# Modulation vectors of two layers: 4 of 24 weight chunks ahead of layer 0, 20 between its projection tiles, on four column tiles

## The edit

1. Only chunks 0 to 3 (layer 0's `sh1` and `sc1`) are multiplied in the prelude. SP issues them at once, without waiting for the constants. The other 20 are read one at a time into one buffer `LATE` (in `ROWS`), each when the one before has been used (`late_used`), and PE multiplies them in layer 0: behind mms(0), mms(2), mms(4) and `late_v(0)` of each of PA's 4 iterations, behind mms(0) and mms(2) of KV and of QP.
2. A chunk is multiplied on four column tiles of 32: the stationary operand is `SC[:, k, :]` widened to 32 columns (2 used, 30 zero), the moving one 128 columns of the chunk. The result is 128 partitions x 128 columns in one bank; DVE adds it to `MODR` (`add_mod`), which holds the rows of both layers as 24 chunks on partitions 0, 1, 32, 33, ... DVE folds no chunk any more; `SEL` and `FOLD` are gone.
3. `mod_columns(l)` is 4 transposes of 128 x 128 in place of 48 of 2 x 128. Layer 1's is moved from behind stage A to behind PA's loop, its DVE part too.
4. The store to `mod_d` and `rows_c(., 0)` move from ACT's queue to SP's, behind the last chunk and ahead of `w_out(0)` and `experts(0)`.
5. ACT issues `ctx`, `x` and rope when chunk 1 has landed, not when 8 chunks have been used. DVE first zeroes half of `ROWS` (`rows_zero`), and ACT's loads of `b_mod` (4 DMAs) wait for that.

```diff
@@ sync @@
+            for u in range(FIRST):
+                sp.dma_start(WM[u], mod_chunk(u)).then_inc(S(f"wmod_loaded{u}"), 16)
+            def late(first, end):
+                for n in range(first, end):
+                    if n:
+                        sp.wait_ge(S("late_used"), n)
+                    sp.dma_start(LATE, mod_chunk(FIRST + n)).then_inc(S("late_loaded"), 16)
...
+            for i in range(PA.iters):
+                PA.wait(sp, "w_free", i + 1)
+                for dst, start in ((0, 0), (128, 512), (256, 1024)):
+                    sp.dma_start(WC[i % 2][...], we[...]).then_inc(PA.s(f"w_loaded{i % 2}"), 16)
+                if i:
+                    late(4 * i - 3 if i > 1 else 0, 4 * i + 1)
+            late(13, 15)
             sp.wait_ge(S("a0_w_free"), 5)
             sp.dma_start(WC[0][:, :, 0:256], we[:, :, 2048:2304]).then_inc(S("kv_loaded"), 16)
+            late(15, 17)
             sp.wait_ge(S("a0_w_free"), 6)
             for h in range(8):
                 sp.dma_start(WQ[...], ...)
+            late(17, NLATE)
+            sp.wait_ge(S("mod_added"), NLATE + FIRST)
...
+            rows_c(sp, 0)
             w_out(0, ...)
@@ tensor @@
+            def mod_rows(bank, w):
+                for k in range(KT):
+                    for j in range(4):
+                        last = mm(PB[32 * j:32 * (j + 1), bank, 0:P], SC[:, k, :], w[:, k, P * j:P * (j + 1)], start=k == 0, stop=k == KT - 1)
+                return last
+            def late_mod(n):
+                pe.wait_ge(S("late_loaded"), (n + 1) * 16)
+                pe.wait_ge(S("mod_added"), n + FIRST)
+                mod_rows(0, LATE).then_inc(S("late_used"), 1)
...
                 for t in range(NT):
                     mms(t)
+                    if t in LATE_AT[:len(late)]:
+                        late_mod(late[LATE_AT.index(t)])
                     if t:
                         trans(t - 1)
                 if ph is PA:
                     late_v(0, range(3))
+                if len(late) > len(LATE_AT):
+                    late_mod(late[-1])
                 trans(NT - 1)
@@ scalar @@
-            act.wait_ge(S("wmod_used"), 8)
+            act.wait_ge(S("wmod_loaded1"), 16)
...
-            rows_c(act, 0)
@@ vector @@
             def a_body(i):
                 for t in range(NT):
                     rope(PA, i, t, 0, 4, False)
+                    if t in LATE_AT:
+                        late_add(i * 4 + LATE_AT.index(t))
+                late_add(i * 4 + 3)
                 attention(PA, i, lambda i, s: i * P)
```

More of the change, by code:

```diff
@@ L330, in _, with mod_chunk @@
         def _(sp):
[L331 to L347, removed]
+            def mod_chunk(g):
+                return A["w_mod"][g // 12].rearrange("(k p) n -> p k n", p=P)[:, :, 512 * (g % 12):512 * (g % 12 + 1)]
+            for u in range(FIRST):
[5 more added lines that the diff above has]
+                    sp.dma_start(LATE, mod_chunk(FIRST + n)).then_inc(S("late_loaded"), 16)
             def head_weights(ph, src, parts, cols):
@@ L484, in stage_a, with project_rows @@
                     pe.wait_ge(S("hTd"), NT)
-            def project_rows(ph, i, w, width, trs):
+            def project_rows(ph, i, w, width, trs, late):
                 def mms(t):
@@ L1393, in _ @@
[L1393 to L1399 removed]
+            ve.wait_ge(S("bmod_loaded"), 64)
+            scales = MODR.rearrange("p (s c) n -> p s c n", s=4)[:, :, 2:4, :]
@@ new lines, in _ @@
+            mod_columns(0, 4).then_inc(S("mod_ready"), 1)
+            ve.wait_ge(S("mod_ready"), 1)
+            for n in range(NT):
+                m = m_of(n)
+                ve.wait_ge(S("xT"), n + 1)
+                for k in range(4, KT):
+                    last = v.tensor_scalar(HT[:, k, P * n:P * (n + 1)], PB[:, 2 * (n % 2) + 1, P * (k - 4):P * (k - 3)],
+                                           MT[:, 0, m, 8 + k:9 + k], MT[:, 0, m, k:k + 1], ALU.mult, ALU.add)
+                last.then_inc(S("hTd"), 1)
@@ new lines, in late_add, with next_columns @@
+            def late_add(n):
+                ve.wait_ge(S("late_used"), n + 1)
+                add_mod(n + FIRST, 0).then_inc(S("mod_added"), 1)
+            def next_columns():
+                ve.wait_ge(S("lnt"), 1)
+                st.then(mod_columns(1, 2))
+                for m in range(2):
+                    shift, scale = MT[:, 1, m, 0:KT], MT[:, 1, m, KT:2 * KT]
+                    st.then(v.tensor_tensor(LNT2[:, m, :], LNT[:, 1, :], scale, ALU.mult))
+                    st.did(v.tensor_tensor(shift, shift, LNT2[:, m, :], ALU.add))
+                    last = v.tensor_tensor(scale, scale, LNT[:, 0, :], ALU.mult)
+                    if m == 0:
+                        st.then(last)
+                last.then_inc(S("mod_ready"), 1)
@@ L1808, in _ @@
             loop(PA, NT * 3 + NT * 2, a_body)
-            for t in range(NT):
-                rope(KV, 0, t, 2, 2, True)
-            ve.wait_ge(S("kv_rope"), NT)
-            for t in range(NT):
-                rope(QP, 0, t, 1, 8, True)
+            next_columns()
+            for ph, tab, groups, late in ((KV, 2, 2, (16, 17)), (QP, 1, 8, (18, 19))):
+                for t in range(NT):
+                    rope(ph, 0, t, tab, groups, True)
+                    if t in LATE_AT[:2]:
+                        late_add(late[LATE_AT.index(t)])
+                if ph is KV:
+                    ve.wait_ge(S("kv_rope"), NT)
             loop(PBB, 12, b_body)
```

136 lines of the change are left out of this document (48 added, 88 removed).

## What the kernel has to compute

```python
s_c, s_cc = silu(c), silu(c_ctx)
for l in range(2):
    mod   = s_c  @ w_mod[l] + b_mod[l]      # 1024 x 6144, 25 MB a layer
    mod_c = s_cc @ w_mod[l] + b_mod[l]
    sh1, sc1, g1, sh2, sc2, g2 = split(mod, 6)       # the same for mod_c
    h_l = x * (1 + sc1) + sh1;  h_c = ctx * (1 + csc1) + csh1
    mix_l, mix_c = even_mixer(...) if l == 0 else odd_mixer(...)
    x = layer_norm(ALPHA * x + g1 * mix_l, ...)      # the same for ctx
    y = hier_moe(x * (1 + sc2) + sh2, ...)           # 32 experts
    x = layer_norm(ALPHA * x + g2 * y, ...)
```

## Baseline

| | before |
|---|---|
| median of 3 runs | 2551.03 us (2548.14 to 2554.03) |
| the profiled execution | 2553.03 us, its span 2551.3 us |
| PE busy | 2241.8 us (88%) |
| PEld / DVE / ACT / POOL busy | 1214.0 / 740.0 / 478.0 / 380.5 us |
| granted TensorE clock, mean | 0.942 of full speed |
| DMA | 546 MB, 214 GB/s over the span |
| chain that ended last | PE 83%, DVE 6%, issue 3%, DMA 3%, ACT 3% |

### Profiler output for the unedited kernel

One profiled execution on the slowest core, in us unless ns is written; L12 is line 12 of the kernel. 1 busy time (PEld: TensorE's weight loads), 2 busy tenths in 40 slices (PEclk: granted clock), 3 DMA queues, 4 the chain that ended last, 5 costly groups with the idle time before them and its releaser, 6 DMA issues.

```text
span 2551.3 us, 40264 instructions
## 1 busy us (share of the span) xinstructions
PE 2241.8 (88%) x15695; PEld 1214.0 (48%) x15695; DVE 740.0 (29%) x1763; ACT 478.0 (19%) x1127; POOL 380.5 (15%) x505
## 2 busy tenths in 40 slices
PE   7798888877994999999997499999977999999991
PEld 1136777455553444444442277777643444444440
DVE  4454444534465011011011722122363011011005
ACT  0012222244200111111111423233200111111111
POOL 0000000500000222222221201001002222222211
PEclk9899999989995999999999699999987999999996
DMA  9964111010204799999995311121425999999983
GB/s 344 337 225 128 29 37 33 1 66 0 107 25 153 284 389 387 386 388 379 384 390 215 106 47 40 29 74 56 164 85 198 374 378 387 385 382 375 374 319 102
DMA packets 272838, 546.01 MB, mean 214 GB/s; under 512 B 28957, under 2 KB 67541, under 8 KB 271369
## 3 DMA queue, kind: packets, MB, share of 16 engines
q1 hardware_dynamic: 246640, 489.85, 53.0%
q10 hardware_dynamic: 8912, 28.51, 3.3%
q0 software_dynamic: 17232, 26.94, 3.3%
HBM read 541.93 MB, written 36.43 MB: 227 GB/s over the span
## 4 chain that ended last, share of the span: by engine, by line
PE 83%; DVE 6%; issue 3%; DMA 3%; ACT 3%; POOL 1%; ACTq 1%; POOLq 0%; DVEq 0%; SPq 0%
PE PB L738 18%; PE PB L746 9%; PE PB L759 9%; PE PB L492 6%; PE PB L676 5%; PE PB L763 5%; PE PB L449 4%; PE PB L580 4%; PE PB L546 4%; PE PB L637 3%; PE PB L564 3%; PE PB L626 2%; PE PB L629 2%; DMA BIG<-in_w_mod 2%; PE PB L508 2%
## 5 line engine op out<-in xcount | busy, mean ns | idle before, releaser
L738 PE MATMUL PB<-BIG,HT 128*64 128x512 f32 x2048 | 457.0, 599 | 0.0
L738 PEld LDWEIGHTS PB<-BIG,HT 128*64 128x64 f32 x2048 | 142.2, 138 | 269.9 <-issue 269.9
L759 PE MATMUL PB<-BIG,HT 128*64 128x512 f32 x1024 | 233.8, 598 | 1.1 <-ACT HT L1084 1.1
L746 PE MATMUL PB<-BIG,HT 128*32 128x256 f32 x4096 | 234.3, 380 | 0.0
L746 PEld LDWEIGHTS PB<-BIG,HT 128*32 128x32 f32 x4096 | 126.6, 110 | 89.0 <-issue 12.1
L580 PE MATMUL PB<-BIG 128*128 128x128 f32 x1184 | 158.2, 280 | 4.5 <-ACT BIG L1022 4.5
L492 PE MATMUL PB<-BIG,HT 128*128 128x256 f32 (+1 forms) x576 | 156.0, 427 | 3.8 <-DVE OO L1496 3.4
L1675 DVE TENSOR_TENSOR HT<-HT,PB 128x256 f32<-128x256 f32 x64 | 27.0, 422 | 452.4 <-ACT HT L1078 452.4
L449 PE MATMUL PB<-BIG,SC 128*2 128x512 f32 x288 | 129.2, 608 | 26.9 <-DMA BIG<-in_w_mod 26.9
L580 PEld LDWEIGHTS PB<-BIG 128*128 128x128 f32 x1184 | 144.3, 193 | 12.6 <-ACT BIG L1022 7.6
L1265 POOL DMA_INDIRECT HT<-h_rows,IX x128 | 132.9, 1039 | 77.4 <-POOL IX L1262 53.0
(11 more groups left out here) (219 smaller groups left out, 2445.8 us busy)
## 6 DMA issues: line engine op xcount, KB each, us to landing
BIG<-in_w SPq DMA_DIRECT2D x192, 2048.0 KB, 14.3
BIG<-in_w_mod SPq DMA_DIRECT2D x24, 2048.0 KB, 12.8
BIG<-in_w_in_odd SPq DMA_DIRECT2D x24, 512.0 KB, 6.2
OO<-expert_rows ACTq DMA_DIRECT2D x10, 1024.0 KB, 4.8
BIG<-in_w_in_even SPq DMA_DIRECT2D x12, 512.0 KB, 6.3
ROWS<-mod_rows ACTq DMA_DIRECT2D x10, 512.0 KB, 7.3
h_rows<-OO ACTq DMA_DIRECT2D x10, 512.0 KB, 2.7
BIG<-in_w_out_even SPq DMA_DIRECT2D x2, 2048.0 KB, 10.4
```

Of the source, the lines that this page charges most:

```text
L738: last = mm(PB[CA * h:CA * (h + 1), 2 * u, :], XTA[u][:, at:at + CA], W13[u][:, :, k, 256 * h:256 * (h + 1)], start=k == 0, stop=k == KT - 1)
L746: last = mm(PB[CB * q:CB * (q + 1), 2 * u + 1, 0:256], XTB[u][:, at:at + CB], W13[u][:, :, k, P * q:P * (q + 1)], start=k == 0, stop=k == ...
L759: mm(PB[CA * h:CA * (h + 1), 6, :], HTA[u][:, at:at + CA], W2[u][:, f, 512 * h:512 * (h + 1)], start=f == 0, stop=f == 3)
```

## Measured

New time over old: 0.9743, so faster.

| | before | after |
|---|---|---|
| median | 2551.1 us | 2486.25 us (4 runs, 2480.48 to 2489.64) |
| ratio, 95% interval | | 0.9743 (0.9731 to 0.9756) |
| span of the profiled execution | 2551.3 us | 2487.9 us |

A forecast was written before the change was run, and what follows sets the result against it. Prelude bound by PE for the most part, by DMA in places. 130.5 + 9.4 - 41 - 11.1 - 2.8 - 0.6 = 84.4 us less, forecast 2467 us; own range 2450 to 2482 us, wide range 2446 to 2505 us.

The forecast's parts named there:

- the rival of slow loads: Phases PA and KV: late loads land after 10.4 us, 26 us more, 2493 us in all; chance 0.14.
- The wide range: Whole kernel: 2446 to 2505 us, set to keep 2 in 10 outside.
- Term 1: Prelude: chunk 3 lands at 43 us, first projection starts at 59.3 us instead of 189.84 us; 130.5 us less.
- Term 2: First PA iteration: without row loads on ACT's queue, PE's 5.33 us pause and slow tiles go; 9.4 us less.
- Term 3: Layer 0: 20 late products at 2.04 us each, all on the path; 41 us back.
- 57 ns an instruction: Late products: weight loads or issue set the pace, not columns; 36 us more, 2503 us; chance 0.08.
- tiles that don't run together: Late products: at 128 columns an instruction costs 115 ns, 7.4 us a chunk; 107 us more, 2574 us; chance 0.05.
- the turning point of 6.2 us a chunk: Late products: the cost per chunk, 2.04 + 84/20, from which the change would no longer be faster.
- The drain at a change of tiling mode: Late products: if switching tiling drains PE, 40 switches cost 6 us instead of 4 us; 2 us more.
- The rival of the clock: Layer 0: the clock falls behind every pause, 13 pauses at 2.76 us; 36 us more, 2503 us; chance 0.06.
- Term 4: PA and KV: PE waits for late chunks, 4.4 + 2.5 + 4.2 = 11.1 us back, plus 2.8 us for one slow tile.
- Term 5: What else moves: mod_columns(1)'s transposes cost 0.6 us on PE; stores and rows_c on SP cost nothing.

The follow-up runs named there:

- the repeated profile: The changed kernel measured again with no edit; median 2481.1 us (2477.4 to 2492.2).
- the fastest kernel: Changed kernel with copy behind QP, PE's iterations written out, late loads reordered and halved, ctx, x and rope on SP's queue; 2452.5 us, ratio 0.961.

## Review

### Why the prediction came out as it did

**The number and the steps.** 2486 us is nearer to the rival of slow loads (2493 us) than to the forecast, but not by that rival's way: late loads landed after 8.4 us in the median, not 10.4 us. In the profile of the changed kernel the missing 21 us are made up roughly so: 8 us the loop's head, 6 us the copy's pause and the slow product behind it, 4 us the first late product, 4 us the short waits for `LATE`, and 2 us behind KV; the prelude gave 4 us back. The wide range that held was drawn for the rivals; neither the loop nor the copy was among them, so that the time still fell inside it is in that part luck.

**Term 1, the prelude: right, 4.3 us too cautious.** Chunk 3 was there at 40.5 us (43 us said), held by the queue with x and rope as the row had shown; the first projection at 55.0 us (59.3 us). In the profiles of kernels with the same order of loads it was 53.9 to 57.7 us.

**Term 2, iteration 0's own pause: right in kind**, 7 us where 9.4 us stood, by the run that moved the row loads alone. The term took it that the iteration would be as long as the second; the other 2.4 us are slow first tiles, which don't hang on the row loads.

**Term 3, the products: right.** 1.95 us where 2.04 us stood. The rivals of 57 ns an instruction and of tiles that don't run together have no row: 64 instructions in 1.95 us are 30 ns each. The run on one tile showed the rival's end, 7.05 us a product and slower than before up to the experts, which fits the turning point of 6.2 us a chunk. The drain at a change of tiling mode that the Trainium skill's "TensorEngine Tiling (Array Packing)", section Key Properties, states has little room here: in the fastest kernel iteration 2, with no wait for `LATE`, takes 66.4 us (184.5 to 250.9 us) where it took 58.4 us, so 2.0 us for each product with both its switches, 0.16 us more than sixteen groups at 0.115 us; the sum had 0.2 us. The rival of the clock falls too: behind pauses of 0.6 to 1.8 us the product still took 1.95 us.

**Term 4, the pauses: right in kind, short in sum, and one step of it wrong.** Behind mms(2) and mms(4) they were 0.6 to 1.8 us (0.9 and 0.2 to 0.5 us said), so 2.1 us an iteration where 1.1 us stood; in KV 4.3 us, as said (4.2 us), with 1.6 us for the slow product; before the first product 4.6 us in one profile and 2.6 us in the next (2.5 us said). The step that failed is the last: "POOL's 3.8 MB copy in the first iteration starts when mms(5) is done, when the fourth chunk is mostly in: nothing." Mostly in isn't in: a load's last packets share the engines with packets of 30 KB, and the pause was 0 to 12.45 us. The profiles with and without the copy show it as the cause. It also fits the spread of 15 us in the times of one kernel, since the three kernels with the copy behind QP spread over 2.7 to 5.4 us; that part is argued, not shown.

The 7.9 us for a lone load held in the median (8.5 us in the repeated profile), not the estimate of 6.8 us by the fit in the Trainium skill's "DMA: Bandwidth & Descriptors", section on the anatomy of one DMA, which is given there for GpSimd's DMAs, while SyncE issues these: the short pauses were there.

**What no step had:** the loop. Term 3 counted the late products' time and not their instructions, 256 more an iteration, 512 in TensorE's loop of two. The jump back then costs 5.4 to 5.8 us of "issue" (0.65 us of which an iteration starts behind attention anyway) and a slower tile behind it, 6.4 to 8.1 us in all, in every profile of a kernel with this loop; written out it is gone. 64 more an iteration are enough for the pause, 32 more are not.

**Term 5: right.** Stage C waited for no row (in the waits from 440 to 760 us none is for these loads, which SP had issued by 435 us); QP and what follows came out 1.9 us longer than said.

### What to carry to other kernels

Work that waits for DMA at the start of a kernel can be laid between the tiles of a later stage with idle DMA engines, if its own engine time there is small; count that time first, since all of it comes back (here 20 x 1.95 us against 135 us). Count the instructions too: a loop body that grows can lose its free jump back. And look at what other queue starts a large transfer just there: a load that is nearly in can still be held up by it.

### What the runs showed of the hardware that wasn't expected

- Four column tiles of 32 keep running together with 128 moving columns: 64 fp32 instructions in 1.95 us, against 7.05 us for the same product as 16 instructions of 512 columns on one tile.
- The head of a TensorE loop whose two iterations had grown from about 330 to 585 matmul instructions each cost 5.44 to 5.84 us of "issue" at the jump back, in seven profiles. With about 394 it cost 5.54 us, with about 362 or 330 there was none.
- A 2 MB load on one queue, asked for about 4 us before a copy with 30 KB packets on another, landed after 7.8 to 21.7 us from one execution to the next (13.9 us in the first profile of the changed kernel).
- With x and rope on ACT's queue a chunk on SP's landed 33.9 us after its issue; with x and rope behind it on its own queue it landed after 21.7 us, and stage A waited 10.64 us for x in its place.
